# Five moves in the hand-written instruction order of a hybrid attention and MLP block on eight cores

## The chip, the cores and the metric

The kernel runs on one Trainium2 chip (trn2), as one program on 8 cores, each with its own 128 rows of the sequence. The time of a run is that of its slowest core, in device microseconds. The engines are called by the profile's names: PE is TensorE (PEld its weight loads), DVE is VectorE, ACT is ScalarE, POOL is GpSimd, SP is SyncE, which here issues nearly all DMA transfers.

## The reference, cut to what matters

All arrays are float32; there are 1024 tokens and 1024 columns, and one layer.

```python
h = rms_norm(x, g_mix)
z = h @ w_in        # columns: q | k | v  (branch A),  c_q | c_kv | k_rope  (branch B),  gate_A | gate_B
y_a = swa_sink_attention(q, k, v, ...)      # window of 2 chunks of 64, distance bias, sinks, QK norm
q = (rms_norm(c_q) @ w_uq)                  # 8 heads x 96 (64 plain + 32 rotary)
kv = (rms_norm(c_kv) @ w_ukv)               # 8 heads x (64 key + 64 value)
y_b = mla_attention(...)                    # all keys so far, QK norm, rotary on the last 32 columns
merged = sigmoid(gate_A) * (y_a @ w_branch_a) + sigmoid(gate_B) * (y_b @ w_branch_b)
x = x + merged @ w_out
x = x + square(relu(rms_norm(x) @ w_ff1)) @ w_ff2
```

## The kernel before, in words

Each core computes its own 128 output rows. Branch B needs the keys of all tokens, so every core also computes the latent c_kv, the rotary key and the scaled keys of all eight tiles of 128 tokens; tile 0 is its own, tile 1 the one before it, whose last 64 tokens (the halo) serve branch A.

The order of the work is written out by hand: each engine has one list of calls, and semaphores tie the lists together. An engine runs its list in order, so a call that waits holds up all behind it. SP loads everything in one list on one DMA queue; a load waits where its buffer must come free first.

Weights come in 106 units of 512 KB (0 to 7 for q, k, v and c_q, 8 and 9 for w_uq with 384 KB, 10 to 25 for the gates, then branches, output and MLP). A product in float32 is made of three passes in the fp32r format: `split_hi(u)` on ACT writes the rounded part w_hi, `split_lo(u)` on DVE the rest w_lo, and PE multiplies hi by hi, lo by hi and hi by lo (`unit`, L1280).

The first 105 us interleave these strands:

- Start. `clear` (L1779) zeroes the small tile `junk`, on which PE's eight `warm` matmuls (L1295) and ACT's first sine wait. DVE's `wckv_scale(0)` and `(1)` (L1784) wait for the two halves of w_first. PE then runs `z_tile(0)`, `(1)`, `(2)` (L1309), which also need the x tiles.
- Units 0 to 7, `qkc_unit` (L1280), give q in PSUM bank 4, c_q with k and v of the own tokens in bank 5, k and v of the halo in bank 6. When the last has run, DVE's `q_read` (L1817) copies the query bank, ACT's `cq_read` (L887) and `kva_read` (L891, L893) the others. PE's `kv_tile(0)` (L1332), the keys of tile 0, waits for q_read since it writes bank 4; `cq_transpose` waits for cq_read.
- `key_distance` on DVE (L1809 to L1811) makes the distances of branch A. They are first needed by `scores_a_bias(0)` and, through dist_ready, by `qb_read`.
- For each tile n: ACT's `x_square(n)` (L818) sums the squares of x, `z_read` and `z_squares` those of the latent; POOL's `token_scales(n)` (L748 to L758) makes the scales of the tokens; DVE's `latent_scale(n)` (L1885) uses them. ACT's `k_square(n)` (L851) and DVE's `key_sum(n)` (L1881) sum the squares of the keys; POOL's `key_scales(n)` (L764 and the power at L686) makes their scales; DVE's `key_scale(n)` (L1892) and `key_rope(n)` (L1915) apply them; PE's `key_transpose(n)` (L1289) turns the tile, and ACT's `kT_read(n)` (L858) stores it.
- POOL has one list: angles, rope tables, then token_scales and key_scales of tile 0 to 7 in turn, with the scales of the own tokens, the halo and the query between them.
- `score_gains` (L1835 to L1839) prepares two small gain columns that `qaT_read` needs.
- After `key_transpose(3)`, ACT stores it, loads the exponential's table, runs `z_read(6)`, `z_squares(6)`, `split_hi(19)` and `qT_read` (L941); PE's `scores_a(0)` (L1389) waits for qT_read.

After that come the heads of branch B, the branch products, the output product and the MLP, bound together by the same semaphores; the change doesn't touch their lists.

```python
            def q_read():
                dve.wait_ge(unit_used, U_UQ)
                dve.wait_ge(rope_ready, 2)
                dve.tensor_copy(q_nat[:, :, :].rearrange("p h c -> p (h c)"), PS[:, 4, :]).then_inc(q_copied, 1)
```

The functions that the diff touches are printed below; the lists themselves stand at the end of each engine's function.

Of the kernel before, what the change touches and what calls it, by code (L numbers as in the profile page):

```python
# [101 lines left out]
def build(nc, t):  # L102
    with ExitStack() as ctx:
# [695 lines left out]
        def _(act):  # L799
            def split_hi(u):  # L800

                s, w = SLOT[u], unit_width(u)
                if u == 0:
                    act.wait_ge(wckv_landed[0], 16)
                act.wait_ge(raw_landed[s], 16 * LOADS[u])
                if u >= HI_RING:
                    act.wait_ge(unit_used, u - HI_RING + 1)
                g = unit_gain(u)
                start = HALF if u == 0 else 0
                if u == 0:  # L810
                    act.activation(w_hi[0][:, 0:HALF], raw[s][:, 0:HALF], ACT.Copy, scale=g).then_inc(first_half_hi, 1)
                act.activation(w_hi[u % HI_RING][:, start:w], raw[s][:, start:w], ACT.Copy, scale=1.0 if g is None else g  # L812
                               ).then_inc(hi_done, 1)

            def x_square(n):

                act.wait_ge(x_nat_landed[n % 2], 16 * (n // 2 + 1))
                act.activation(x_nat[n % 2][:, :], x_nat[n % 2][:, :], ACT.Square, accum_out=x_ss[:, n:n + 1]  # L818
                               ).then_inc(x_squared, 1)
# [69 lines left out]
            def kva_read():  # L889
                act.wait_ge(unit_used, U_UQ)  # L890
                act.activation(kva_own[:, :, :, :].rearrange("p a h c -> p (a h c)"), PS[:, 5, 0:256], ACT.Copy  # L891
                               ).then_inc(kva_copied, 1)
                act.activation(kva_halo[:, :, :, :].rearrange("p a h c -> p (a h c)"), PS[0:HALO, 6, 0:256], ACT.Copy  # L893
                               ).then_inc(kva_copied, 1)
# [165 lines left out]
            split_hi(7)  # L1060
            wkv_high()
            split_hi(8)
            x_square(0)
            cq_read()
            kva_read()
            split_hi(9)
            cqT_high()
            k_square(0)
# [199 lines left out]
        def _(pe):  # L1268
# [43 lines left out]
            def ckv_transpose(n):  # L1312
                if n == 0:
                    pe.wait_ge(small_in, 16)
                pe.wait_ge(z_copied, n + 1)
                pe.wait_ge(z_ss_ready, 2 * (n + 1))
                transposes(lambda i: ckvT_at(n), [z_c[n % 3][:, 0:KV_RANK]], ckvT_done)
# [278 lines left out]
            ka_transpose()  # L1596
            kv_tile(4)
            ckv_transpose(5)
            key_transpose(3)
            z_tile(6)  # L1600
            kv_tile(5)
            qb_transpose()
            ckv_transpose(6)
# [147 lines left out]
        def _(dve):  # L1751
# [29 lines left out]
            def wckv_scale(i):  # L1781
                dve.wait_ge(wckv_landed[i], 16)
                w = w_first[:, 4 * CR * (1 - i):4 * CR * (2 - i)].rearrange("p (k c) -> p k c", c=CR)
                dve.tensor_tensor(w, w, spread(cols[:, G_MIX + 4 * i:G_MIX + 4 * i + 4].rearrange("p (k o) -> p k o", o=1), [P, 4, CR]),  # L1784
                                  ALU.mult).then_inc(wckv_ready, 1)
# [270 lines left out]
            def out_add(i):  # L2056
                s = OUT_PARTS[i]
                if i == 0:
# [2 lines left out]
                dve.scalar_tensor_tensor(out=x_own[:, s], in0=pair(6)[:, s], scalar=x2_var[:, :], in1=x_own[:, s],  # L2061
                                         op0=ALU.mult, op1=ALU.add).then_inc(out_ready, 1)

            wckv_scale(0)
            clear()
            wckv_scale(1)
            hT_low(0)
            hT_low(1)
# [10 lines left out]
            split_lo(7)  # L2079
            wkv_low()  # L2080
            wv_scale()
            key_distance()
            split_lo(8)
            q_read()
            cqT_low()
            latent_scale(0)
            key_sum(0)
# [22 lines left out]
            split_lo(15)  # L2110
            key_sum(3)
            key_rope(2)
            score_gains()
            key_scale(2)
            split_lo(16)
            ckvT_low(4)
            scale_own()
# [254 lines left out]
```

## Time and profile before

| what | value |
|---|---|
| median of 3 runs | 264.57 us (264.12 to 265.32) |
| the profiled execution | 265.32 us; its span on the slowest core, core 0, is 263.5 us |
| spans of the eight cores | 260.8 to 263.5 us |
| busy on core 0: PE, DVE, ACT, POOL | 248.9, 209.0, 197.2, 76.0 us |
| mean granted TensorE clock, core 0 | 0.950 |
| mean DMA rate | 256 GB/s |

The span runs from a core's first to its last instruction; the 1.8 us between it and the execution's own time lie around it. PE's busy time is that of a pipelined engine whose ends are modelled, so 94% does not mean that PE sets the end in every stage; the chain of waits tells that. POOL is busy in the first 100 us only. The profiled execution is the slowest of the three runs.

### The profile page before, as it was taken

The numbers are of one execution on the slowest core, as the hardware profiler recorded it, in microseconds if no ns is written. First come the engines' busy times: TensorE is split into PE (matmuls) and PEld (weight loads), VectorE is DVE, ScalarE is ACT, GpSimd is POOL, SyncE is SP. The second block draws the span as 40 slices with busy tenths as digits, with TensorE's granted clock in tenths as the row PEclk, the third lists the DMA queues.
The fourth block names the chain that finished last, engine by engine and source line by source line (L and its number), as shares of the span: only waits on it lengthen the run. The fifth ranks groups of instructions, "written<-read, shape, count | busy, mean of one in ns | idle before, by whom it ended". The sixth has DMA issues, their size and how long they took to land.

```text
span 263.5 us, 3758 instructions; the slowest of 8 cores (260.8 to 263.5 us)
## 1 busy us (share of the span) xinstructions
PE 248.9 (94%) x1292; PEld 208.6 (79%) x1292; DVE 209.0 (79%) x287; ACT 197.2 (75%) x291; POOL 76.0 (29%) x116
## 2 busy tenths in 40 slices
PE   2999979998999989999999999999999999999995
PEld 2988769886787858589998776888888888888883
DVE  1367759878787987996936999996979779999982
ACT  3286567986799866777684687899798989778760
POOL 0489858998898950000000000000000000000000
PEclk9998879988999999999999999998898899999999
DMA  6999999999619999596205799999999999992002
GB/s 174 286 332 334 311 319 344 323 317 335 215 47 281 313 336 371 155 271 241 80 2 164 225 313 310 343 333 340 330 317 333 321 326 342 321 355 116 1 0 80
DMA packets 19491, 67.56 MB, mean 256 GB/s; under 512 B 2440, under 2 KB 2954, under 8 KB 19342
## 3 DMA queue, kind: packets, MB, share of 16 engines
q1 hardware_dynamic: 19312, 67.32, 78.8%
q8 instruction: 10, 0.16, 0.3%
q14 instruction: 9, 0.07, 0.1%
q10 hardware_dynamic: 160, 0.00, 0.0%
HBM read 66.78 MB, written 0.52 MB: 255 GB/s over the span
## 4 chain that ended last, share of the span: by engine, by line
PE 58%; POOL 15%; DMA 9%; DVE 9%; issue 5%; ACT 2%; SPq 0%; DVEq 0%; POOLq 0%; ACTq 0%
PE PS L1280 37%; DMA x_nat<-in_x_tokens 8%; PE PS L1289 6%; PE PS L1484 5%; POOL k_scale L686 4%; PE PS L1463 4%; DVE w_lo L1768 4%; PE PS L1309 3%; POOL c_to_x L755 2%; POOL cx_ms L751 2%; PE PS L1295 1%; POOL cx_scale L686 1%; DMA w_first<-in_w_first 1%; POOL qk_scale L686 1%; POOL k_ms L764 1%
## 5 line engine op out<-in xcount | busy, mean ns | idle before, releaser
L1770 DVE SCALAR_TENSOR_TENSOR w_lo<-raw,w_first,w_hi 128x1024 fp32r<-128x1024 f32 (+1 forms) x57 | 71.0, 1277 | 10.8 <-ACT w_hi L812 10.7
L812 ACT ACTIVATE w_hi<-raw,w_first 128x1024 fp32r<-128x1024 f32 (+2 forms) x58 | 64.2, 1130 | 7.5 <-PE PS L1280 4.3
L1768 DVE TENSOR_TENSOR w_lo<-raw,w_hi 128x1024 fp32r<-128x1024 f32 x48 | 57.6, 1221 | 8.0 <-ACT w_hi L812 5.5
L812 ACT ACTIVATE w_hi<-raw 128x1024 fp32r<-128x1024 f32 x48 | 50.1, 1059 | 12.0 <-PE PS L1280 12.0
L1280 PE MATMUL PS<-w_hi,x2T_hi 128*128 128x512 f32 x64 | 21.6, 420 | 0.0
L1280 PE MATMUL PS<-w_lo,x2T_hi 128*128 128x512 f32 x64 | 21.2, 415 | 0.0
L1280 PE MATMUL PS<-w_hi,x2T_lo 128*128 128x512 f32 x64 | 21.1, 414 | 0.0
L1280 PE MATMUL PS<-w_hi,uT_hi 128*128 128x512 f32 x64 | 19.9, 392 | 0.0
L1280 PE MATMUL PS<-w_lo,uT_hi 128*128 128x512 f32 x64 | 19.7, 389 | 0.0
L1280 PE MATMUL PS<-w_hi,uT_lo 128*128 128x512 f32 x64 | 19.7, 389 | 0.0
L1309 PE MATMUL PS<-w_first,xT 128*128 128x160 f32 x128 | 19.6, 310 | 0.0
L1309 PEld LDWEIGHTS PS<-w_first,xT 128*128 128x128 f32 x128 | 18.8, 200 | 0.4 <-issue 0.4
L1280 PE MATMUL PS<-w_hi,hT_hi 128*128 128x512 f32 (+1 forms) x56 | 18.2, 420 | 0.0
L1280 PE MATMUL PS<-w_lo,hT_hi 128*128 128x512 f32 (+1 forms) x56 | 17.4, 403 | 0.2
L1280 PE MATMUL PS<-w_hi,hT_lo 128*128 128x512 f32 (+1 forms) x56 | 17.0, 398 | 0.0
L686 POOL TENSOR_TENSOR k_scale<-k_ms,minus_half 128x8 f32<-128x8 f32 x8 | 16.4, 2050 | 0.7
L1484 PE MATMUL PS<-pT,c_nat 128*128 128x128 f32 x128 | 15.6, 275 | 0.0
L1484 PEld LDWEIGHTS PS<-pT,c_nat 128*128 128x128 f32 x128 | 15.0, 192 | 0.7 <-issue 0.5
L1280 PEld LDWEIGHTS PS<-w_lo,x2T_hi 128*128 128x128 f32 x64 | 13.1, 205 | 2.8
L1280 PEld LDWEIGHTS PS<-w_hi,x2T_lo 128*128 128x128 f32 x64 | 13.1, 205 | 2.8
L1280 PEld LDWEIGHTS PS<-w_hi,x2T_hi 128*128 128x128 f32 x64 | 12.8, 205 | 2.8 <-DVE x2T_lo L2041 0.4
L1280 PEld LDWEIGHTS PS<-w_lo,uT_hi 128*128 128x128 f32 x64 | 12.0, 188 | 2.5
(248 smaller groups left out, 490.6 us busy)
## 6 DMA issues: line engine op xcount, KB each, us to landing
raw<-in_w SPq DMA_DIRECT2D x64, 512.0 KB, 7.0
raw<-in_wg SPq DMA_DIRECT2D x16, 512.0 KB, 14.0
raw<-in_wq SPq DMA_DIRECT2D x8, 512.0 KB, 13.4
x_nat<-in_x_tokens SPq DMA_DIRECT2D x8, 512.0 KB, 11.4
raw<-in_wo SPq DMA_DIRECT2D x8, 512.0 KB, 9.4
xT<-in_x_all SPq DMA_DIRECT2D x7, 512.0 KB, 12.8
raw<-in_wa SPq DMA_DIRECT2D x4, 512.0 KB, 12.2
raw<-in_wb SPq DMA_DIRECT2D x4, 512.0 KB, 14.9
```

The lines of the kernel that those rows point to most:

```text
L686: return pool.tensor_tensor(out, in_, minus_half[0:in_.shape[0], 0:in_.shape[1]], ALU.pow)
L751: then(pool.tensor_scalar(c_ms, c_ss[:, c], 1.0 / KV_RANK, x_eps[:, c], ALU.mult, ALU.add))
L755: pool.tensor_scalar(c_to_x[:, c], c_ms, cx_scale[:, n, 0:1], cx_scale[:, n, 1:2], ALU.mult, ALU.mult).then_inc(c_to_x_ready, 1)
L764: then(pool.tensor_scalar(k_ms[:, n, :], k_ss[:, n, :], 1.0 / QK, r_ms[:, c], ALU.mult, ALU.add))
L812: act.activation(w_hi[u % HI_RING][:, start:w], raw[s][:, start:w], ACT.Copy, scale=1.0 if g is None else g).then_inc(hi_done, 1)
L1280: ins = pe.matmul(out, sides[low_side], w[:, c], start=first and n == 0, stop=last and n == 2)
L1289: ins = pe.transpose(out_of(i), tile, ident[0:k, 0:k])
L1309: ins = pe.matmul(PS[:, z_bank(n), 0:CR], xT[n % 3][:, k, :], w_ckv[k], start=k == 0, stop=k == KD - 1)
L1463: ins = pe.matmul(out, q, k[:, c], start=i == 0, stop=i == len(products) - 1)
L1484: ins = pe.matmul(PS[:, 7, P * (h % 4):P * (h % 4 + 1)], c_nat[:, k, :], pT[h % 2][:, k, :], start=k == 0, stop=k == T - 1)
L1768: dve.tensor_tensor(w_lo[s][:, 0:w], raw[s][:, 0:w], hi, ALU.subtract).then_inc(unit_ready, 1)
L1770: dve.scalar_tensor_tensor(out=w_lo[s][:, 0:w], in0=raw[s][:, 0:w], scalar=g, in1=hi, op0=ALU.mult, op1=ALU.subtract).then_inc(unit_ready, 1)
```

## The change

Five moves of calls within their lists; no instruction is added, removed or resized.

```diff
@@ ACT
             split_hi(8)
-            x_square(0)
             cq_read()
             kva_read()
+            x_square(0)
             split_hi(9)
@@ PE
             ckv_transpose(5)
+            z_tile(6)
             key_transpose(3)
-            z_tile(6)
             kv_tile(5)
@@ DVE
+            clear()
             wckv_scale(0)
-            clear()
             wckv_scale(1)
@@
             wv_scale()
+            q_read()
+            split_lo(8)
             key_distance()
-            split_lo(8)
-            q_read()
             cqT_low()
@@
             key_rope(2)
+            key_scale(2)
             score_gains()
-            key_scale(2)
             split_lo(16)
```

On DVE, where units 0 to 7 end (rows L1770 are split_lo, L1817 is q_read, L1809 to L1811 key_distance):

```order
 L1798 SCALAR_TENSOR_TENSOR wk_lo<-wkv_raw,w_first,wk_hi 128x512
 L1803 TENSOR_SCALAR wv<-wkv_raw,w_first 128x512
+L1817 COPY q_nat<-PS 128x512
+L1770 SCALAR_TENSOR_TENSOR w_lo<-raw,w_first,w_hi 128x768
 L1809 CAST dist<-pos_key_i 128x192
 L1810 TENSOR_SCALAR dist<-dist,pos_c 128x192
 L1811 SCALAR_TENSOR_TENSOR dist<-dist 128x192
-L1770 SCALAR_TENSOR_TENSOR w_lo<-raw,w_first,w_hi 128x768
-L1817 COPY q_nat<-PS 128x512
 L1821 TENSOR_TENSOR cqT_lo<-PS,cqT_hi 128x256
```

The query bank is read ahead of unit 8's low part and of the distances, which stood before both.

On ACT, at the same place (L818 is x_square(0), L887 cq_read, L891 and L893 kva_read):

```order
 L883 ACTIVATE wk_hi<-wkv_raw,w_first 128x512
 L812 ACTIVATE w_hi<-raw,w_first 128x768
-L818 ACTIVATE x_nat,x_ss<-x_nat 128x1024
 L887 ACTIVATE cq_nat<-PS 128x256
 L891 ACTIVATE kva_own<-PS 128x256
 L893 ACTIVATE kva_halo<-PS 64x256
+L818 ACTIVATE x_nat,x_ss<-x_nat 128x1024
 L812 ACTIVATE w_hi<-raw,w_first 128x768
```

The square of x's tile 0 moves behind the three reads of PSUM.

On PE, behind the gates' first half (L1289 with k_nat is key_transpose(3), L1309 is z_tile(6), L1332 is kv_tile(5)):

```order
 L1289 MATMUL PS<-small,z_c 128x128
-L1289 MATMUL PS<-small,k_nat 96x128 x8
-L1309 MATMUL PS<-w_first,xT 128x160 x8
+L1309 MATMUL PS<-w_first,xT 128x160 x8
+L1289 MATMUL PS<-small,k_nat 96x128 x8
 L1332 MATMUL PS<-wk_hi,ckvT_hi 128x512
 L1332 MATMUL PS<-wk_lo,ckvT_hi 128x512
```

The eight latent matmuls of tile 6 now run ahead of the eight transposes of tile 3.

## Rows read from the trace of the kernel before

**Rows 1.** The page: the chain that ended last, by engine

```profile
PE 58%; POOL 15%; DMA 9%; DVE 9%; issue 5%; ACT 2%; SPq 0%; DVEq 0%; POOLq 0%; ACTq 0%
```

**Rows 2.** Timeline, core 0, POOL: start us, us, instruction, [idle before <-releaser]

```profile
33.46 0.62 POOL L748 TENSOR_SCALAR cx_ms<-x_ss 128x1 f32<-128x1 f32 x1 [0.86 <-ACT x_nat L818]
...
36.39 0.34 POOL L758 TENSOR_SCALAR r_ms<-r_ms,c_to_x 128x1 f32<-128x1 f32 x1
38.67 0.98 POOL L764 TENSOR_SCALAR k_ms<-k_ss,r_ms 128x8 f32<-128x8 f32 x1 [1.94 <-DVE k_ss L1881]
...
41.48 0.20 POOL L748 TENSOR_SCALAR cx_ms<-x_ss 128x1 f32<-128x1 f32 x1
...
97.36 0.28 POOL L764 TENSOR_SCALAR k_ms<-k_ss,r_ms 128x8 f32<-128x8 f32 x1 [2.01 <-DVE k_ss L1881]
```

**Rows 3.** Timeline, core 1, POOL: key_scales(0) and key_scales(7)

```profile
37.07 0.98 POOL L764 TENSOR_SCALAR k_ms<-k_ss,r_ms 128x8 f32<-128x8 f32 x1 [1.18 <-DVE k_ss L1881]
...
95.70 0.28 POOL L764 TENSOR_SCALAR k_ms<-k_ss,r_ms 128x8 f32<-128x8 f32 x1 [2.01 <-DVE k_ss L1881]
```

**Rows 4.** Timeline, core 7, POOL: token_scales(1)

```profile
40.78 0.19 POOL L748 TENSOR_SCALAR cx_ms<-x_ss 128x1 f32<-128x1 f32 x1 [0.65 <-ACT x_nat L818]
```

**Rows 5.** Spans and granted clocks of two cores

```profile
core 0: 263.5 us, clock 0.950
core 1: 261.8 us, clock 0.955
```

**Rows 6.** Timeline, core 0, all engines, where units 0 to 7 end

```profile
32.06 0.27 DVE L1809 CAST dist<-pos_key_i 128x192 f32<-128x192 int32 x1
32.15 1.06 ACT L818 ACTIVATE x_nat<-x_nat 128x1024 f32<-128x1024 f32 x1 [1.31 <-DMA x_nat<-in_x_tokens]
...
33.20 0.36 ACT L887 ACTIVATE cq_nat<-PS 128x256 f32<-128x256 f32 x1
...
33.95 0.68 DVE L1817 COPY q_nat<-PS 128x512 f32<-128x512 f32 x1
34.00 0.93 ACT L812 ACTIVATE w_hi<-raw,w_first 128x768 fp32r<-128x768 f32 x1
...
34.78 0.77 PE L1332 MATMUL PS<-wk_hi,ckvT_hi 128*128 128x512 f32 x1 [2.24 <-DVE q_nat L1817]
...
37.81 0.68 DVE L1881 TENSOR_REDUCE k_ss<-k_sq 128x8 f32<-128x512 f32 x1
...
38.89 1.06 ACT L818 ACTIVATE x_nat<-x_nat 128x1024 f32<-128x1024 f32 x1
```

**Rows 7.** Timeline, core 1, PE: kv_tile(0)

```profile
34.08 0.47 PE L1332 MATMUL PS<-wk_hi,ckvT_hi 128*128 128x512 f32 x1 [0.87 <-DVE q_nat L1817]
```

**Rows 8.** Core 0 by stretches: busy per engine, then PE's granted clock, DMA share, GB/s

```profile
36.00:37.00 1.00, 1.00 (x4) 0.76 (x3) 0.00 (x0) 0.14 (x1) 0.62 (x2) 0.50 0.89 324
```

**Rows 9.** Timeline, core 0: the start, and unit 4

```profile
5.06 3.78 PE L1295 MATMUL PS<-junk 128*128 128x128 f32 x16 [5.06 <-DVE junk L1779]
...
23.65 3.97 DVE L1770 SCALAR_TENSOR_TENSOR w_lo<-raw,w_first,w_hi 128x1024 fp32r<-128x1024 f32 x3 [1.50 <-ACT w_hi L812]
...
25.05 0.89 PE L1280 MATMUL PS<-w_lo,hT_hi 128*128 128x512 f32 x3
```

**Rows 10.** Timeline, core 0, PE: key_transpose(2)

```profile
60.25 1.23 PE L1289 MATMUL PS<-small,k_nat 128*96 128x128 f32 x8 [0.61 <-issue]
```

**Rows 11.** Timeline, core 0: key_transpose(3), z_tile(6) and behind them

```profile
68.50 1.05 PE L1289 MATMUL PS<-small,k_nat 128*96 128x128 f32 x8 [0.65 <-DVE k_nat L1915]
69.38 2.34 PE L1309 MATMUL PS<-w_first,xT 128*128 128x160 f32 x16
...
74.91 1.54 PE L1389 MATMUL PS<-kaT,qaT 66*128 66x192 f32 x8
```

**Rows 12.** Timeline, core 0: DVE's key_sum(5) and POOL's key_scales(5)

```profile
79.81 0.68 DVE L1881 TENSOR_REDUCE k_ss<-k_sq 128x8 f32<-128x512 f32 x1
...
82.06 0.27 POOL L764 TENSOR_SCALAR k_ms<-k_ss,r_ms 128x8 f32<-128x8 f32 x1
```

## The prediction

> **What bounds the kernel now.** I read the page's chain of waits first. It is PE for 58% of the span and POOL for 15% [rows 1]; in order of time POOL's share lies between 41 and 92 us, where the chain goes from one small POOL operation to the next. So I read POOL's own timeline there. On core 0 POOL begins token_scales(1) at 41.48 and key_scales(7) at 97.36, 55.88 us later [rows 2]. I then set the cores side by side. On core 1 key_scales(0) starts at 37.07 and key_scales(7) at 95.70, that is 58.63 us; on core 0 it is 38.67 to 97.36, 58.69 [rows 2, 3]. From there to the end of the span core 0 takes 263.5 - 97.36 = 166.14 us and core 1 261.8 - 95.70 = 166.10 [rows 2, 3, 5]. Two cores that differ by 1.7 us in span thus differ by 1.6 us already when POOL starts on the keys of tile 0, and by next to nothing after that. The reader is to see that **the start of POOL's chain sets the time**: whatever moves token_scales(1) moves the end one for one, and PE's own gaps in that stage are filled by waiting anyway. As a formula: span = start of token_scales(1) + 55.88 + 166.14, or + 222.0.
>
> What holds that start? POOL does token_scales(0) from 33.46 to 36.73, then sits idle 1.94 us until DVE's key_sum(0), which runs 37.81 to 38.49 [rows 2, 6]. Behind that stands PE's kv_tile(0), which starts at 34.78 after 2.24 us of idle time that q_read ended [rows 6]. PE had finished unit 7 at 34.78 - 2.24 = 32.54. Call this moment E. q_read started only at 33.95, since DVE was in key_distance from 32.06 and then in unit 8's low part [rows 6].
>
> **The change part by part.**
>
> *The query bank first.* q_read moves from 33.95 to E + 0.03 = 32.57 (estimate: core 1's kv_tile(0) starts 0.87 after its own E, of which 0.68 is the copy [rows 6, 7]). kv_tile(0) then starts near 32.54 + 0.87 = 33.41 instead of 34.78, 1.37 us earlier. Nothing is removed: key_distance and unit 8's low part, together the 1.9 us from 32.06 to 33.95 [rows 6], now run from 33.25 to 35.2, beside PE's kv_tile(0) and cq_transpose. Their readers are later: the low part of the latent query cannot start before ACT's copy, near 35.4 by the next part.
>
> *PE's clock.* In 36 to 37 us the granted clock is 0.50, the lower of its levels of 1.2 and 2.4 GHz [rows 8]; this follows the 2.24 us gap. On core 1, with a gap of 0.87, kv_tile(0)'s first matmul took 0.47 us against 0.77 on core 0 [rows 6, 7]. With the short gap I expect the higher level: some 0.3 us per matmul at most, over six of them under 1 us, which lets kv_tile(0) end sooner still.
>
> *The square behind the reads.* This is the part that works against the first. x_square(0) ran 32.15 to 33.30, before E was of any use to ACT [rows 6]. Now ACT waits for E: the three reads take 34.00 - 33.20 = 0.80, so they end at 33.37, and x_square(0) ends 1.15 later, at 34.52. POOL starts token_scales(0) 0.16 after that (33.30 to 33.46 before), at 34.68. It took 36.73 - 33.46 = 3.27 [rows 2], of which 0.43 is the first operation's 0.62 against the 0.19 of the same one later [rows 2, 4]. So POOL is done at 37.52 to 37.95. The key sum can come no earlier than about then: latent_scale(0) stands ahead of key_sum(0) on DVE and waits for a scale that POOL makes within token_scales(0), so with the sum's 0.68 and the 0.86 from its start to POOL's [rows 2, 6] both reach key_scales(0) at nearly the same moment. I take 38.0, just behind POOL's later end, against 38.67: **0.65 us earlier** on core 0, with the ends 0.5 and 1.0. The 1.37 us at PE are thus cut to half by ACT's list. x_nat's and x's next loads are issued up to 1.2 us later by SP, which waits for x_square(0); DMA is fully busy in these windows (share 0.89 in the one shown [rows 8]) and the loads ahead of them are still in flight, so this costs nothing; without that backlog it would cost the 1.2.
>
> token_scales(1) then starts 41.48 - 0.65 = 40.83 on core 0. x_square(1) allows it: it runs from 38.89, when its tile has landed, to 40.04 [rows 6]. On core 7 the tile lands later and POOL already waited for this square: 40.78 stays [rows 4].
>
> *The cores.* The metric is the slowest. Core 1 has E at 34.08 - 0.87 = 33.21 [rows 7] and gains nothing from q_read, which found DVE free; it pays for the square. By the same working, 38.0 + (33.21 - 32.54) = 38.67 for key_scales(0) against 37.07 [rows 3]; its token_scales(1) would come at 41.48, as late as the slowest core's now. What it gets back hangs on the next part.
>
> *The clear first.* The warm matmuls started at 5.06, released by the memset, and took 3.78 [rows 9]. Now they run from about 1, and z_tile(0) starts when w_first and x have landed. Up to 3.8 us are gained there, but unit 4 lands late: on core 0 DVE waited 1.50 us for its high part, and its low part, ready at 23.65 + 1.3 = 24.95, is used at 25.05 [rows 9]. So core 0's E moves by 0.1 us. Core 1 ran its PE stream some 0.7 us behind core 0, and had no such wait; I give its E 0.5 us back (between 0 and 0.7). Its token_scales(1) comes at 41.0.
>
> *key_scale(2) ahead of score_gains.* PE idled 0.61 us before key_transpose(2) at 60.25 [rows 10]. DVE's key_scale(2), ahead of the five small gain operations, ends that wait sooner. What is late next is the low part of unit 17, behind latent_scale(3), which waits for POOL. Worth 0 at the end; that cover is POOL's chain.
>
> *z_tile(6) ahead of key_transpose(3).* PE filled 67.85 to 68.50 with a wait [rows 11]. z_tile(6) takes it, 2.34 us less 0.2 of overlap, so key_transpose(3) starts at 70.0, 1.5 later. PE's own work is 0.65 ahead, but ACT is in between: kT_read(3), the table load, z_read(6), unit 19, qT_read all start 1.4 to 1.5 later, and scores_a(0) with them: 76.35 instead of 74.91 [rows 11]. DVE's bias and maximum follow, and key_sum(5), which ended at 80.49, ends near 81.9; POOL takes it up at 82.06 [rows 12]. The delay is 1.45, the room 1.57. If POOL comes 0.65 earlier and the strand that feeds it does too, this costs 0; if that strand is held by arrivals from memory, up to 0.5 leaks into the chain. I take 0 with an end of 0.5.
>
> **Sum.** Slowest token_scales(1) before 41.48; after, cores 0, 7 and 1 at 40.8, 40.8 and 41.0. I take 40.9: 40.9 + 222.0 = 262.9 against 263.5, that is -0.6 us. The profiled execution took 265.32, which would be 264.7; its time stands 0.75 above the median of 264.57. On the median: **264.0 us**.
>
> *A row and a rule.* On POOL the first operation of token_scales(0) took 0.62, the same one later 0.19 [rows 2, 4], while DVE ran a low part. The Trainium skill's page "SBUF — State Buffer", section "Who interferes with whom", says that a VectorE instruction with both inputs in SBUF locks out a GpSimd instruction that reads SBUF, and whichever starts first makes the other wait. By it, key_distance's last step, moved beside token_scales(0), would add about its own length, under 0.4 us, to POOL's start, so -0.2 instead of -0.6; the trace agrees that such stretching exists.
>
> **The rivals.**
>
> *A, the cancel.* The late square takes all that the early read gives: POOL's chain is stretched as on core 0 (3.27 and more) and core 1 gets nothing back from the clear. token_scales(1) at 41.5: 264.6. For it: core 1's row. Against: core 0's 1.94 us of idle POOL, which pays for a later start.
>
> *B, slower.* The swap at key_transpose(3) overtakes POOL's chain. Place: key_sum(5) on DVE. It decides from the point where that sum is later by more than 1.57 us against POOL. Price: the delay of 1.45 with none of the room used, since POOL's own 0.65 is spent and the following list of ACT keeps the order: up to 264.6 + 1.4 = 266.0. Against it: PE and ACT both had waits in that stretch, and the 1.45 comes out under the 1.57.
>
> *C, more.* The early start of PE helps all cores: E moves by 0.7 on the late ones, POOL's token_scales(0) meets no DVE operation (37.52), no swap cost: key_scales(0) 1.0 to 1.5 earlier, so 263.0.
>
> *D, nothing of it.* Each load of x lands when it lands; if x_square(1) is bound by its tile on most cores, as on core 7, the start stays within 0.3 of now: 264.4. That the moves don't take place is excluded by the order of instructions.
>
> **How the numbers follow.** A measurement of this kernel can tell about 0.5% (1.3 us) from no change. Forecast 0.45; A and D together 0.25; C 0.18; B 0.12. Only part of C passes 1.3 us faster; with the clock, which differs between executions, I give faster 0.20; B past 1.3 with some mishap, slower 0.11; the rest, 0.69, is within. The range takes the bounds of the sum (0.5 to 1.0 on core 0, 0.5 of leak) and reaches into C and B: 262.7 to 265.4.
>
> **What would show it.** In the changed profile: PE's idle time before kv_tile(0) about 0.9 us on all cores and no half-speed clock behind it; x_square(0) about 1.2 later and POOL's wait for the first key sum below 0.5 us; key_scales(0) near 38.0 on core 0; the warm matmuls at 1 us; key_transpose(3) behind z_tile(6), scores_a(0) 0.8 later or more, and POOL's chain still 55.9 us from token_scales(1) to key_scales(7). The forecast is wrong if that last distance changes by over 0.7 us, or if the slowest core's token_scales(1) is not between 40.3 and 41.5.

## The result

Over 20 runs each, side by side, the changed kernel takes 265.98 us (265.43 to 267.79) and the kernel before 265.16 us (264.12 to 266.28). The ratio is 1.0039, with a 95% interval of 1.0024 to 1.0055: slower by 0.8 us. The forecast of 264.0 us had the wrong sign, and its range of 262.7 to 265.4 missed. On one of the chips of the experiments, where most executions of the kernel before are granted less clock and take 274 us, the same change takes 262.8 us, 4.5% less; most of that is the clock's doing, and it is told below.

### The profile page after: what moved, and what is told of

Read it like the earlier page. It is cut to its first block, busy times and chain, and to the rows that moved or that the text cites. A ratio compares the mean times of both kernels' runs of the same rounds, so it can differ in the third digit from the quotient of the medians.

```text
span 265.1 us, 3758 instructions; the slowest of 8 cores (263.3 to 265.1 us)
## 1 busy us (share of the span) xinstructions
PE 250.0 (94%) x1292; PEld 208.3 (79%) x1292; DVE 209.0 (79%) x287; ACT 196.8 (74%) x291; POOL 77.8 (29%) x116
## 4 chain that ended last, share of the span: by engine, by line
PE 60%; POOL 18%; DVE 9%; issue 5%; ACT 3%; DMA 3%; SPq 1%; DVEq 0%; POOLq 0%; ACTq 0%
PE PS L1280 40%; PE PS L1289 6%; PE PS L1484 5%; PE PS L1463 4%; DVE w_lo L1768 3%; POOL k_scale L686 3%; DMA pos_i<-in_pos_cols 3%; POOL ang L708 2%; POOL ang L707 2%; PE PS L1309 2%; ACT w_hi L812 1%; POOL k_ms L764 1%; POOL cx_scale L686 1%; POOL r_ms L752 1%; POOL c_to_x L755 1%
## 5 line engine op out<-in xcount | busy, mean ns | idle before, releaser
L1770 DVE SCALAR_TENSOR_TENSOR w_lo<-raw,w_first,w_hi 128x1024 fp32r<-128x1024 f32 (+1 forms) x57 | 70.9, 1277 | 12.0 <-ACT w_hi L812 11.9
L1768 DVE TENSOR_TENSOR w_lo<-raw,w_hi 128x1024 fp32r<-128x1024 f32 x48 | 57.6, 1221 | 8.0 <-ACT w_hi L812 5.5
L1309 PE MATMUL PS<-w_first,xT 128*128 128x160 f32 x128 | 22.7, 340 | 3.0 <-DMA xT<-in_x_first 2.1
L1309 PEld LDWEIGHTS PS<-w_first,xT 128*128 128x128 f32 x128 | 21.4, 222 | 4.2 <-DVE w_first L1784 2.8
L1280 PE MATMUL PS<-w_hi,hT_hi 128*128 128x512 f32 (+1 forms) x56 | 17.6, 407 | 0.0
L1280 PE MATMUL PS<-w_hi,hT_lo 128*128 128x512 f32 (+1 forms) x56 | 16.3, 384 | 0.0
L1280 PEld LDWEIGHTS PS<-w_lo,hT_hi 128*128 128x128 f32 x56 | 10.1, 193 | 5.3 <-DVE w_lo L1770 3.1
```

Source lines behind the costliest of these rows:

```text
L1280: ins = pe.matmul(out, sides[low_side], w[:, c], start=first and n == 0, stop=last and n == 2)
L1309: ins = pe.matmul(PS[:, z_bank(n), 0:CR], xT[n % 3][:, k, :], w_ckv[k], start=k == 0, stop=k == KD - 1)
L1768: dve.tensor_tensor(w_lo[s][:, 0:w], raw[s][:, 0:w], hi, ALU.subtract).then_inc(unit_ready, 1)
L1770: dve.scalar_tensor_tensor(out=w_lo[s][:, 0:w], in0=raw[s][:, 0:w], scalar=g, in1=hi, op0=ALU.mult, op1=ALU.subtract).then_inc(unit_ready, 1)
```

## The profile after

The chain of waits, by engine, against [rows 1]: PE and POOL have both grown.

```profile
PE 60%; POOL 18%; DVE 9%; issue 5%; ACT 3%; DMA 3%; SPq 1%; DVEq 0%; POOLq 0%; ACTq 0%
```

Spans and granted clocks, the counterpart of [rows 5]. Core 1 was 1.7 us shorter than core 0; it is now the longest.

```profile
core 0: 263.8 us, clock 0.978
core 1: 265.1 us, clock 0.959
core 2: 265.1 us, clock 0.968
```

Timeline of core 0 (start us, us, instruction, [idle before <-releaser]), the counterpart of [rows 2, 6]:

```profile
33.30 0.47 PE L1332 MATMUL PS<-wk_hi,ckvT_hi 128*128 128x512 f32 x1 [0.88 <-DVE q_nat L1817]
...
34.57 0.19 POOL L748 TENSOR_SCALAR cx_ms<-x_ss 128x1 f32<-128x1 f32 x1 [1.93 <-ACT x_nat L818]
...
37.60 0.98 POOL L764 TENSOR_SCALAR k_ms<-k_ss,r_ms 128x8 f32<-128x8 f32 x1
...
40.42 0.19 POOL L748 TENSOR_SCALAR cx_ms<-x_ss 128x1 f32<-128x1 f32 x1
...
97.48 0.27 POOL L764 TENSOR_SCALAR k_ms<-k_ss,r_ms 128x8 f32<-128x8 f32 x1 [2.02 <-DVE k_ss L1881]
```

The start of POOL's chain did what was forecast, and more. kv_tile(0) waits 0.88 instead of 2.24 us and its first matmul takes 0.47 instead of 0.77, key_scales(0) has no wait left, and token_scales(1) is at 40.42 instead of 41.48. But key_scales(7) is no earlier: 97.48 against 97.36. **The stretch between them, 55.88 before, is 97.48 - 40.42 = 57.06.** It is 57.06 to 57.19 on all eight cores. Behind it, 263.8 - 97.48 = 166.3 us are left, as before.

Core 1, against [rows 3]:

```profile
41.93 0.19 POOL L748 TENSOR_SCALAR cx_ms<-x_ss 128x1 f32<-128x1 f32 x1
...
98.99 0.27 POOL L764 TENSOR_SCALAR k_ms<-k_ss,r_ms 128x8 f32<-128x8 f32 x1 [2.02 <-DVE k_ss L1881]
```

So the slowest token_scales(1) is at 41.93, where 40.9 was forecast. The sum of this execution is 41.93 + 57.06 + 166.1 = 265.1, against 41.48 + 55.88 + 166.14 = 263.5 before: +0.45 at the start, +1.18 in the stretch.

**Where the stretch grew.** Set side by side, POOL's operations differ in two places on core 0. From token_scales(3) to key_scales(3) it takes 6.00 instead of 5.50 us, from key_scales(4) to token_scales(5) 7.0 instead of 6.28; every other piece is equal within 0.1. First place: DVE's split_lo(16) (L1770) beside POOL's token_scales(3), core 0 before:

```profile
60.06 1.28 DVE L1770 SCALAR_TENSOR_TENSOR w_lo<-raw,w_first,w_hi 128x1024 fp32r<-128x1024 f32 x1
60.07 0.24 POOL L750 TENSOR_SCALAR x_eps<-cx_ms 128x1 f32<-128x1 f32 x1
60.40 1.07 POOL L751 TENSOR_SCALAR cx_ms<-c_ss,x_eps 128x1 f32<-128x1 f32 x1
61.57 0.82 POOL L752 TENSOR_SCALAR r_ms<-r_ss,x_eps 128x1 f32<-128x1 f32 x1
```

and after, with key_scale(2) ahead of score_gains:

```profile
58.98 1.27 DVE L1770 SCALAR_TENSOR_TENSOR w_lo<-raw,w_first,w_hi 128x1024 fp32r<-128x1024 f32 x1
59.02 1.31 POOL L750 TENSOR_SCALAR x_eps<-cx_ms 128x1 f32<-128x1 f32 x1
60.44 1.07 POOL L751 TENSOR_SCALAR cx_ms<-c_ss,x_eps 128x1 f32<-128x1 f32 x1
61.62 0.26 POOL L752 TENSOR_SCALAR r_ms<-r_ss,x_eps 128x1 f32<-128x1 f32 x1
```

These are operations on one element per lane, 0.2 to 0.3 us each. Beside split_lo one of them takes 1.3, and it ends within 0.1 of split_lo's end. Before, L750 got in at the very moment split_lo began, within 0.01 us, and L751 was held; now L750 comes 0.04 us behind and is held for 1.31, and L751 is held by the operations behind split_lo. The distance alone does not tell which one is held: on the same core of the changed kernel another L750, as far behind another split_lo, was not.

```profile
47.25 1.30 DVE L1770 SCALAR_TENSOR_TENSOR w_lo<-raw,w_first,w_hi 128x1024 fp32r<-128x1024 f32 x1 [0.77 <-ACT w_hi L812]
47.29 0.23 POOL L750 TENSOR_SCALAR x_eps<-cx_ms 128x1 f32<-128x1 f32 x1
```

Second place: split_lo(19) beside POOL's scales of the query, core 0 after:

```profile
74.18 0.26 POOL L770 TENSOR_SCALAR cq_eps<-cq_ss,x_eps 128x1 f32<-128x1 f32 x1
...
74.32 1.28 DVE L1770 SCALAR_TENSOR_TENSOR w_lo<-raw,w_first,w_hi 128x1024 fp32r<-128x1024 f32 x1 [1.28 <-ACT w_hi L812]
74.53 1.16 POOL L771 TENSOR_SCALAR cq_eps<-cq_eps 128x1 f32<-128x1 f32 x1
...
76.12 0.41 DVE L1915 TENSOR_TENSOR k_nat<-kr_rot,k_scale 128x256 f32<-128x256 f32 x1
76.14 1.93 POOL L686 TENSOR_TENSOR qb_scale<-qb_ss,minus_half 128x8 f32<-128x8 f32 x1
```

and core 0 before:

```profile
73.06 1.68 POOL L686 TENSOR_TENSOR k_scale<-k_ms,minus_half 128x8 f32<-128x8 f32 x1
...
73.80 1.28 DVE L1770 SCALAR_TENSOR_TENSOR w_lo<-raw,w_first,w_hi 128x1024 fp32r<-128x1024 f32 x1 [0.19 <-ACT w_hi L812]
...
76.24 1.67 POOL L686 TENSOR_TENSOR qb_scale<-qb_ss,minus_half 128x8 f32<-128x8 f32 x1
```

Before, this split_lo began while POOL was in its 1.68 us power operation, and neither lengthened the other; L770 took 0.47 and L771 0.23. From that power to the next it was 3.18 us, and is 3.64 now (72.50 to 76.14). The next power then takes 1.93 instead of 1.67, since it begins 0.02 behind DVE's L1915. So of the 0.7, 0.46 is at split_lo(19) and 0.26 behind it. The swap delays ACT's kT_read(3), hence the high part of unit 19, hence split_lo(19), which now meets the short operations behind the power, and all of DVE behind it.

**The start.** The warm matmuls begin at 1.07 or 1.08 on every core, but the matmuls of z_tile(0) to (2) have to wait for their data. Core 1 by stretches (columns as in [rows 8]), after:

```profile
6.00:8.00 2.00, 0.61 (x5) 0.36 (x3) 0.85 (x2) 0.16 (x1) 0.00 (x0) 0.97 0.94 261
8.00:10.00 2.00, 1.97 (x7) 1.98 (x8) 1.20 (x2) 0.47 (x1) 0.00 (x0) 0.50 0.88 280
...
16.00:18.00 2.00, 2.00 (x10) 1.96 (x9) 0.22 (x1) 1.16 (x7) 1.67 (x5) 0.50 1.00 342
18.00:20.00 2.00, 2.00 (x15) 1.96 (x14) 1.68 (x3) 2.00 (x4) 1.83 (x3) 0.97 1.08 359
```

PE is busy 0.61 of 2 us, and then works at 0.50 of its clock, the lower level, for some 10 us. Its end of unit 7, E, comes at 33.93 instead of 33.21. Core 5 does the same from 8 to 14 us; at the start of the kernel before, no core did. Core 2, as long as core 1 with 265.1 us, lost time in another way: its E came at 33.71 instead of 32.54. PE, core 2 after:

```profile
5.79 2.47 PE L1309 MATMUL PS<-w_first,xT 128*128 128x160 f32 x8 [0.94 <-DMA xT<-in_x_first]
```

On core 0 the same eight matmuls took 1.32. So PE ran at half rate on core 2 although the record of the clock says 1.00; on cores 3 and 4 they took 2.47 too.

## Experiments

Theory 1, the cause as I had it before the experiments: the stretch grows at the two places shown, each by its own move, because POOL and DVE hold each other up there; the reads are a gain of their own; the early clear brings the 0.50 clock on some cores. Rivals are named with each run. The chips of the experiments grant TensorE less than that of the result: in the kernel before, most cores have a mean clock of 0.88 and a span of 270 to 274 us; others keep 0.98 to 1.00 and take 258 to 261. Traces of edits with the old clear show what such a core does: it falls to 0.81 between 12 and 18 us and comes back to 1.00 at 170 to 180 us. Since the metric is the slowest core, I also give the **share of cores, over all runs of a kernel, with a mean clock above 0.95**.

**The parts alone** (one chip; before 275.47 us, 0 of 192 cores above 0.95).

```
e1:  clear ahead of wckv_scale(0)
e2:  q_read, split_lo(8), key_distance / cq_read, kva_read, x_square(0)
e3:  z_tile(6) ahead of key_transpose(3)
e4:  key_scale(2) ahead of score_gains
```

> The kernel before with only the clear put first. Theory 1 (the time is the slowest core's start of POOL's token_scales(1), plus a stretch that only the two moves at 58 and 68 us lengthen): the stretch from token_scales(1) to key_scales(7) stays at 55.9 us on all cores; the waits that now stand between the warm matmuls and the latent tiles let TensorE's granted clock fall to 0.50 on one or two cores, whose units 0 to 7 then end up to 1 us later; median 0 to 0.8 us above before. Theory 2 (all of the loss comes from the start, the stretch only reacts to its phase): the stretch itself grows, to about 57 us, and the median is 0.8 us or more above before.

> The kernel before with the query bank read first on VectorE and the square of tile 0 behind the three reads on ScalarE, nothing else. Theory 1: key_scales(0) starts 5.2 us after the end of unit 7 on every core, near 37.6 where that end is at 32.4, so 1.0 earlier than before on the slow cores; the stretch stays 55.9 us; median 0.3 to 0.8 us below before. Theory 2 (an earlier phase makes POOL lose its races for the port): stretch near 57 us, median 0 to 0.5 us above before.

> The kernel before with only z_tile(6) ahead of key_transpose(3). Theory 1: from key_scales(4) to token_scales(5) POOL takes 7.0 us instead of 6.3, all else of the stretch stays, median 0.5 to 0.9 us above before. Theory 2: the stretch stays 55.9 us, no change in the median.

> The kernel before with only key_scale(2) ahead of score_gains. Theory 1: token_scales(3) to key_scales(3) takes 6.0 us instead of 5.5, with the second small operation of token_scales(3) at 1.3 us instead of 0.24; median 0.3 to 0.6 us above before. Theory 2: the stretch stays 55.9 us, no change in the median.

e2: 274.33 us, ratio 0.9969 (0.995 to 0.9988), key_scales(0) at E + 5.18 on every core, faster as expected. Its stretch was 57.4 to 58.8 and not 55.9; at this clock there is no trace of the kernel before to set beside it. e3: 276.37, 1.0057 (1.0036 to 1.0078), slower as expected, but by another mechanism: key_scales(4) to token_scales(5) stayed 6.23. Core 0 of e3, POOL:

```profile
82.18 0.34 POOL L764 TENSOR_SCALAR k_ms<-k_ss,r_ms 128x8 f32<-128x8 f32 x1 [2.25 <-DVE k_ss L1881]
```

In e2 the same key_scales(5) starts at 80.25 without a wait. With the clock at 0.81 PE is late, and the swap's delay goes through key_sum(5), the place that the prediction's rival B named. e4: 275.27, 1.0013 (0.999 to 1.0035), not told from no change, where 0.3 to 0.6 us more were expected; the first place took 6.01 on five cores and 5.62 on three. e1: 277.77 with a single run of six at 262.12 and 32 of 48 cores above 0.95, so a mixture of two clocks and no ratio. In each of the other five runs two or four cores were at 0.87 to 0.89, and the slowest core, which is the metric, came out later than before. The stretch was 55.9 to 56.0 on the four cores of its trace at 1.00, as expected, and 57.2 to 57.6 on the others. That was the first sign that the clear does something to the clock for most of the length of the kernel.

**The change without one move** (another chip; before 273.9 us, 42 of 88 cores above 0.95).

```
e5:  the kernel before
e6:  -            z_tile(6)             e7:  -            key_scale(2)
     +            key_transpose(3)           +            score_gains
                  z_tile(6)                               key_scale(2)
e8:  score_gains: then(dve.memset(gqk_b[:, :], QK ** -0.5))  four times
```

> The kernel before, unedited, so that the runs beside it have a trace of the same chip to stand against. Theory 1 (the loss is made of work on POOL that is held up by DVE at two moved places, and of a lower granted clock at the start): from the start of token_scales(1) to that of key_scales(7) 55.1 to 56.1 us as in the trace shown, with 5.5 us from token_scales(3) to key_scales(3) and 6.2 to 6.3 from key_scales(4) to token_scales(5), if the granted clock outside the first 40 us is 1.00; if it is lower there, PE becomes late and both are longer by waits. Theory 2 (the loss comes from the order on PE, whatever POOL does) says nothing of this run alone.

> The changed kernel with z_tile(6) and key_transpose(3) put back in their old order. Theory 1: token_scales(3) to key_scales(3) stays 6.0 us as in the changed kernel, key_scales(4) to token_scales(5) goes from 7.0 back to 6.3 us, so the time is 0.7 us under the changed kernel's: 0.0 to +0.2% against the kernel before. Theory 2 (the +0.7 us there is not from the swap but follows from the earlier loss, that is POOL meets DVE's split_lo(19) at another moment because it comes 0.5 us later): 7.0 us stays, and the time with it, +0.4%.

> The changed kernel with score_gains back ahead of key_scale(2) on DVE. Theory 1: token_scales(3) to key_scales(3) goes from 6.0 back to 5.5 us, key_scales(4) to token_scales(5) is 7.0 (if the swap alone makes it) or 6.3 (if it takes both moves, since then DVE's split_lo(19) and POOL meet as before); the time is 0.5 us (or 1.2) under the changed kernel's, -0.1 to +0.2% against the kernel before. Theory 2 (the 0.5 us come from PE's or ACT's order after the earlier reads, not from this move): 6.0 us stays.

> The whole change, and score_gains writes its 128x1 constant four times instead of once, so that DVE's split_lo(16) starts some 0.35 us later: DVE does more work and nothing else moves. Theory 1 (who starts first): POOL's 128x1 multiply L750 of token_scales(3) starts before split_lo(16) and takes 0.2 us instead of 1.3, the held-up instruction is the next one, and token_scales(3) to key_scales(3) goes from 6.0 to 5.5 us; the time is 0.3 to 0.6 us under the changed kernel's although DVE has more to do. Theory 2 (the later split_lo or key_scale(2)'s place as such is the cause, or the overlap costs the same whoever starts first): 6.0 us or more, time the same or longer.

This chip gave 1.00 to all cores of all four profiled runs for most of the time, so they compare directly. In us:

| | tok3 to key3 | key4 to tok5 | stretch | median |
|---|---|---|---|---|
| e5, before | 5.50 to 5.57 | 6.24 to 6.29 | 55.1 to 56.1 | 273.9 (this execution 261.28) |
| e6, without swap | 6.01 | 6.24 to 6.29 | 56.3 to 56.5 | 262.36 |
| e7, without gains, seven cores | 5.50 | 6.95 to 7.01 | 56.4 to 56.9 | 262.39 |
| e8, padded gains | 6.02 | 6.95 to 7.01 | 57.0 to 57.3 | 263.04 |

e6 and e7 came out as Theory 1 has it, against their rivals: each move makes its own part, +0.5 and +0.7, and each of the two is 0.7 us under e8, the whole change with a pad. Core 6 of e7 is the odd one, and it shows how fine this is:

```profile
57.46 0.26 POOL L751 TENSOR_SCALAR cx_ms<-c_ss,x_eps 128x1 f32<-128x1 f32 x1
...
57.69 1.27 DVE L1770 SCALAR_TENSOR_TENSOR w_lo<-raw,w_first,w_hi 128x1024 fp32r<-128x1024 f32 x1
57.82 1.28 POOL L752 TENSOR_SCALAR r_ms<-r_ss,x_eps 128x1 f32<-128x1 f32 x1
```

There two short operations were past before split_lo(16) began. The piece took 5.21, 0.3 less; the stretch was 54.1, 2.4 under its neighbours, so most of its gain lies in other pieces. e8 missed its 5.5. Its rows, core 0:

```profile
58.93 0.23 POOL L750 TENSOR_SCALAR x_eps<-cx_ms 128x1 f32<-128x1 f32 x1
...
59.27 1.36 POOL L751 TENSOR_SCALAR cx_ms<-c_ss,x_eps 128x1 f32<-128x1 f32 x1
59.30 1.27 DVE L1770 SCALAR_TENSOR_TENSOR w_lo<-raw,w_first,w_hi 128x1024 fp32r<-128x1024 f32 x1
...
60.73 1.10 POOL L752 TENSOR_SCALAR r_ms<-r_ss,x_eps 128x1 f32<-128x1 f32 x1
```

L750 passed, as expected, but the next one was caught instead, and behind split_lo DVE goes on with three operations of q and kva that catch L752. L751 was caught although by the record it began 0.03 ahead of split_lo. From the start of token_scales(3) to POOL's next power it is 3.14 us (58.65 to 61.79) against 3.12 in the changed kernel (58.72 to 61.84), so letting L750 pass won nothing. Why L752 took 0.82 before and 1.10 here I have not settled.

**The clear, and the second place once more** (a third chip; before 274.73 us, 24 of 160 cores above 0.95).

```
e9:   the change, with  wckv_scale(0)  ahead of  clear()
e10:  -            split_lo(19)         e11:  -WARM = 8
      +            key_scale(4)               +WARM = 16
                   split_lo(19)
e12:  as e2
```

> The changed kernel with the clear back behind wckv_scale(0) on DVE. Theory 1: no core shows a granted clock of 0.50 between 6 and 18 us (before, and in three edits without the early clear, 0 of 32 cores did; with it 2 or 3 of 8 in five traces), the last core's E (end of unit 7) comes 0.3 to 1.5 us earlier than the changed kernel's 33.93 as against its median core's, and the stretch of token_scales(1) to key_scales(7) stays 57.1 us at a clock of 1.00. Time 0.3 to 0.8 us under the changed kernel's, if the chip is the quick one: 0.0 to +0.3% against before. Theory 2 (the early clear gives back about what it takes): the same time as the changed kernel, +0.4%.

> The whole change, and on DVE split_lo(19) comes one place later, behind the first instruction of key_scale(4); nothing else moves. Theory 1 (POOL's 128x8 multiply L771 is held up by split_lo(19), whose start the later kT_read(3) has put just ahead of it): L771 takes 0.2 us instead of 1.16 and key_scales(4) to token_scales(5) goes from 7.0 to 6.0 to 6.4 us; 0.6 to 0.9 us under the changed kernel's time, 0.0 to +0.2% against before on a quick chip. Theory 2 (the longer way is PE's: scores_a(0), k_square(5) or the order of units behind the swap): 7.0 us stays or grows, since unit 19 is now later on PE.

> The whole change with 16 matmuls on the cleared tile instead of 8, so that PE works on from 1.1 us until about 7 us and its gaps between 4.7 and 8 us are filled. Theory 1 (the 0.50 clock on some cores is granted because PE idles in these gaps, which the early clear made): no core, or at most one, shows 0.50 between 6 and 18 us, and the last core's E comes within 0.7 us of the median core's. Theory 2 (a clock step that has nothing to do with the gaps): 2 or 3 cores show 0.50 as before.

> Only the two moves of part two (query bank read ahead of distances, tile 0's square behind the two reads), against the kernel before, on the chip of this call. Theory 1: E as before, key_scales(0) at E + 5.18 on every core (before: E + 5.2 to 6.3), stretch 55.1 to 56.1 us where the clock is 1.00, so the slowest core is 0.2 to 1.1 us earlier: 0.9958 to 0.9992 of the time before. Theory 2 (the slowest core is set elsewhere): 0.9992 to 1.001.

e9: 275.68 us, 1.005 (1.0015 to 1.0085). No 0.50 at the start, as expected, but 12 of 80 cores above 0.95, and the time over the changed kernel's instead of under it. It also shows the second place at both clocks in one execution: cores 6 and 7, at 1.00, took 7.01 and 6.96 there and a stretch of 57.1; cores 0 to 5, at 0.88, took 6.2 there, waited elsewhere, and had 59.3 to 60.6.

e10: 263.43 us with 58 of 64 cores above 0.95; the ratio of 0.9575 (0.9546 to 0.9605) goes with the clear, since e9, on the same chip without it, has none of this. The second place hardly moved, 6.91. Core 0:

```profile
73.98 0.23 POOL L771 TENSOR_SCALAR cq_eps<-cq_eps 128x1 f32<-128x1 f32 x1
74.27 1.28 DVE L1770 SCALAR_TENSOR_TENSOR w_lo<-raw,w_first,w_hi 128x1024 fp32r<-128x1024 f32 x1
74.30 1.31 POOL L773 TENSOR_SCALAR qb_ss<-qb_ss,cq_eps 128x8 f32<-128x8 f32 x1
```

L771 is free, as expected, and its neighbour pays instead, having come 0.03 us late. The mechanism holds and its number does not: moving the long DVE operation by one place only chooses which short one is held. e11: 38 of 48 cores above 0.95, median 274.39; two cores showed 0.50 between 10 and 14 us, where none or one was expected. PE still had gaps, between 8 and 12 us now, so it tells little. e12: 274.2, 0.9977 (0.9945 to 1.0008), 14 of 96 cores above 0.95, not told from no change; key_scales(0) at E + 5.18 again.

**Does the gap make the clock?** (the chip of the first runs; before 274.14 us, 22 of 88 cores above 0.95). Open was whether PE's gaps at 5 to 12 us, or its early start, kept the cores from 0.81.

```
e13:  the clear and the two moves of the reads; swap and gains as before
e14:  the changed kernel
e15:  e13, WARM = 28
e16:  e2,  WARM = 0
```

> The clear first and the two moves of the reads, without the swap and with score_gains in its old place. Theory 1: stretch of token_scales(1) to key_scales(7) 55.1 to 56.1 us (5.5 and 6.3 us at the two places) at a clock of 1.00, E and the 0.50 on some cores as in the changed kernel; so 1.0 to 1.2 us under e14's time, and no slower than the kernel before where both run at 1.00. Theory 2 (the two moves pay back elsewhere what they cost): within 0.4 us of e14's time.

> The changed kernel, unedited, on the chip of this call. Theory 1 (the early clear's gaps keep most cores from the 0.81 clock where a chip would grant it): over 75% of its cores at a mean clock over 0.95 against under 50% for the kernel before; its quickest runs 262.3 to 263.5 us, the quickest of before, if it has any at 1.00 on all cores, 261.3 to 262.3. Theory 2 (chips differ, the kernels do not): the same share for both.

> As e13, with 28 matmuls on the cleared tile instead of 8, so that PE works from 1.1 us without a gap until about 9 us, when z_tile(0)'s data are there, and goes on from there as in the kernel before. Theory A (PE's gaps between 5 and 12 us make both the 0.50 on some cores and the 1.00 later): no core at 0.50 before 18 us, and the share of cores with a mean clock over 0.95 falls to that of the kernel before (under 50%). Theory B (the early start as such): the share stays over 75%.

> Only the two moves of the reads, clear in its old place, and no matmuls on the cleared tile at all: PE's first work is z_tile(0) at about 5.3 us, with gaps until about 12 us while its data land. Theory A (gaps): the share of cores with a mean clock over 0.95 is over 75%, as with the early clear, and one or more cores show 0.50 before 18 us. Theory B (early start): the share is that of the kernel before, under 50%. If PE runs at half clock from the start because nothing woke it, E is 1 us or more later.

| | median us (range) | ratio to before (95%) | cores above 0.95 |
|---|---|---|---|
| e13, clear and reads | 261.70 (261.19 to 261.81) | 0.951 (0.9449 to 0.957) | 48 of 48 |
| e14, the change | 262.76 (262.41 to 263.92) | 0.9553 (0.9494 to 0.9612) | 48 of 48 |
| e15, no gaps | 274.54 (273.17 to 275.08) | none | 42 of 64 |
| e16, late and no warm | 261.57 (261.15 to 262.12) | 0.9504 (0.9448 to 0.956) | 48 of 48 |

e13 is 1.06 us under e14, as Theory 1 has it, with a stretch of 55.9 to 56.0 against 57.1: that is the price of the two moves, measured by the time itself. e14 has no core at 0.88, where 66 of 88 of the kernel before are below 0.95. Core 0 of e15 (timeline of PE, then by stretches), and under it core 4 of the same execution:

```profile
1.08 8.55 PE L1295 MATMUL PS<-junk 128*128 128x128 f32 x56 [1.08 <-DVE junk L1779]
9.46 4.51 PE L1309 MATMUL PS<-w_first,xT 128*128 128x160 f32 x32
...
8.00:14.00 6.00, 6.00 (x49) 6.00 (x48) 1.97 (x3) 1.89 (x7) 3.84 (x7) 1.00 0.95 299
18.00:36.00 18.00, 17.00 (x77) 14.10 (x76) 12.45 (x15) 11.68 (x18) 14.71 (x22) 0.81 1.00 319
100.00:200.00 100.00, 99.37 (x513) 84.13 (x512) 76.83 (x93) 70.25 (x90) 0.54 (x1) 0.86 0.68 218
```

```profile
18.00:36.00 18.00, 15.43 (x79) 12.36 (x78) 12.49 (x15) 11.63 (x18) 14.80 (x23) 1.00 0.99 334
100.00:200.00 100.00, 98.74 (x555) 81.46 (x554) 86.15 (x101) 79.01 (x99) 0.00 (x0) 1.00 0.79 256
```

```profile
core 3: 271.3 us, clock 0.889
core 4: 259.8 us, clock 1.000
```

With the gaps filled the early start is kept, and the time is back at 274.5: in every one of its eight runs two or four cores were at 0.89, so no ratio is taken. But its share, 42 of 64, is neither the under 50% of Theory A nor the over 75% of Theory B, and lies above the 22 of 88 of the kernel before, although PE starts four us earlier and never idles. Neither theory came out. e16 has neither the early start nor the warm matmuls, and no core at 0.81. Its first work, core 0:

```profile
5.22 2.47 PE L1309 MATMUL PS<-w_first,xT 128*128 128x160 f32 x8 [5.22 <-DMA xT<-in_x_first]
8.56 2.47 PE L1309 MATMUL PS<-w_first,xT 128*128 128x160 f32 x8 [0.87 <-DMA xT<-in_x_first]
```

Eight matmuls take 2.47 us, against 1.25 to 1.32 in e11: PE runs at half rate here although the record of the clock says 1.00, so the 0.50 that was expected in the record did not show. Core 2 had no gap at all:

```profile
5.85 7.42 PE L1309 MATMUL PS<-w_first,xT 128*128 128x160 f32 x32 [5.85 <-DMA xT<-in_x_first]
```

These 32 took 4.51 to 4.57 us in e15. So core 2 had neither gap nor early start, and kept 1.00. Its half rate does not set it apart either: in the kernel before the same 32 took 5.50 us on core 0 and 5.79 on core 1, against that 4.51, again under a recorded 1.00. Theory A foretold e16's share and is not the cause, or not all of it.

## Why the prediction was wrong

*The chain that sets the time: right as a chain, not as a constant.* The remainder behind key_scales(7) stayed at 166.1 us on core 1, so all the growth lies in the start and the stretch. The constant failed: the stretch was taken as 55.88 on every core and under every order, but in the trace of the kernel before it runs from 55.11 us on core 5 to 56.12 on core 7, and only cores 0 and 1 had been compared.

*The reads: right in kind, under-sized.* The gap of 0.87 to 0.88, the full clock behind it and the later square came as written. On core 0 key_scales(0) came 1.07 earlier, where 0.65 was taken and 1.0 was the end of the range: E was 0.12 earlier, and token_scales(0) was met by no DVE operation that held it (34.57 to 37.49, 2.92 instead of 3.27), so that POOL was done at the early end of what the working gave. On core 1 the late square cost 1.33 (E + 3.86 before, E + 5.19 after), where the working had 1.6. The rule of the Trainium skill's "SBUF — State Buffer", section "Who interferes with whom", weighed there, made no difference at that place: key_distance's last step ran from 34.63 to 34.99, and L750 beside it took its 0.24.

*"The cover is POOL's chain", so score_gains is worth 0: this step failed.* The cover is no cover when a DVE operation that slides with the move lands on the chain itself. Measured: +0.5.

*The swap, cost 0 with an end of 0.5: this step failed.* scores_a(0) came 35.01 us behind token_scales(1) on core 0, and 33.94 in e6, which has all but the swap; so the swap's own delay is 1.07, not 1.45. (On the clock of core 0 it was 75.43 against 74.91, since the reads had moved all forward.) key_sum(5) stayed in time, with 1.19 us of room instead of 1.57, so the guarded place was safe at this clock. The cost came through split_lo(19), of which the prediction said only that unit 19 starts 1.4 to 1.5 later, and through the power behind it. Measured: +0.7. At a clock of 0.81, e3 shows the guarded place taking the loss after all.

*The clear, worth 0.5 on core 1: wrong sign.* Core 1's E came 0.72 later, with 10 us at 0.50, and core 2's 1.17 later, with a PE at half rate that the record does not show. No run has the change without the clear on the chip of the result, so that the clear is the cause there is argued from the start of the traces. I had looked at where the low part of unit 4 lands, and not at what PE does while it waits.

The sum, step by step: the start of the chain was to move by -0.6 and moved by +0.45 in the profiled executions, the stretch was to stay and grew by 1.18. In the medians the growth of 0.8 less the 1.2 of the stretch leaves an estimated -0.4 for the start. Both of the prediction's own alarms went off: the stretch changed by more than 0.7, and the slowest token_scales(1), at 41.93, was past 41.5.

The prediction had the right rule in hand. The Trainium skill, "SBUF — State Buffer", section "Who interferes with whom", says that a VectorE instruction with two SBUF inputs and a GpSimd one that reads SBUF exclude each other, and that issue order decides. The traces agree that the two get in each other's way: split_lo reads raw and w_hi, and holds 128x1 operations for up to 1.36 us. They agree on the order only in part. The power of 1.68 that had started ahead of split_lo was not lengthened, but neither was that split_lo, 1.28 us as alone; and e8's L751 was held though its record begins 0.03 ahead, a distance at the edge of what these records can tell. The prediction applied the rule at the one place where the change put a DVE operation beside POOL by name, and not to the operations that slide in time because something ahead of them moved.

## What to carry to other kernels

If a chain of tiny POOL operations sets the time, list every long two-input DVE operation that falls beside it, with the distance in us, before and after the edit; a shift of 0.03 us went with a cost of 0.5 here, and in both tries (e8, e10) moving the long one passed the loss to a neighbour. A wait that is filled early in the kernel cannot be judged by its own length: look at the granted clock of all cores behind it, check it against the time of like matmuls, and time such a change on more than one chip. More cores at the full clock are worth nothing to the slowest: e1, e11 and e15 had 66 to 79% of them there and took 274 to 278 us.

## What the runs showed of the hardware

**What PE does in its first 12 us went with its clock up to 170 us and more.** Counted over all runs of the experiments, mean clock above 0.95: kernels with the late clear and 8 warm matmuls 124 of 960 cores (before alone 96 of 536); with the early clear and 8, 330 of 360; early and 16, 38 of 48; early and 28, 42 of 64; none, 48 of 48. Nothing else differs behind 15 us but the orders tested above. A core that fell to 0.81 in 12 to 18 us stayed at it until 170 to 180 us and paid 11 to 13 us; one that did not, ran at 1.00 although PE was just as busy (98.7 of 100 us in 100 to 200). The chip drifts as well: the same one gave the kernel before 0 of 192 cores above 0.95 in the first runs and 22 of 88 in the last, so the comparison is firmest between runs taken together (e9 with 12 of 80 against e10 with 58 of 64; before with 22 of 88 against e14 and e16 with 48 of 48). What it is in those microseconds these runs do not settle. On the chip of the result the cores of both kernels came back from 0.81 within some 15 us (core 0 before: 0.81 from 20 to 32 us, mean 0.950), so there was little to save.

The Trainium skill, "TensorE: Matmul & The Clock Gate", section "Seeing it yourself", describes a peak-current limit of 13/16 of the clock, that is 0.81, which takes a whole die once three of its cores run dense matmuls and holds while the load lasts. The level agrees. The rest agrees in part: cores of one die often differed (e9: core 5 at 0.885, core 6 at 1.000), in pairs; the same dense load ran at 1.00 behind other first 12 us; and e15's core 0 was back at 1.00 in 180 to 230 us with PE busy for 49.6 of the 50.

**In the changed kernel the 0.50 clock came after gaps of 1.42 us (core 1) and 2.49 us (core 5), and not on every core that had them.** Core 0 had as little work between 6 and 8 us (0.58 of 2) as core 1 (0.61), and a gap of 2.44 us, and kept 1.00; its next eight matmuls took 1.33.

**The record of the clock can say 1.00 while PE runs at half rate.** Eight matmuls of 128x160 took 2.47 us at the start of e16's core 0 and of the changed kernel's core 2, against 1.25 to 1.33 in e11 and on the changed kernel's core 0, all under a recorded 1.00.

**Beside split_lo, tiny POOL operations were held, and split_lo was not.** In the rows shown it takes 1.27 to 1.30 us whichever began first, and POOL's operations of 0.2 to 0.3 us up to 1.36.

**The best version tried.** e13, the clear and the reads, was under the changed kernel by 1.06 us on one chip and under the kernel before by 4.9%. On the chip of the result it was not run; from the terms measured there I estimate the stretch's 1.2 us less than the change, some 264.8 us, just under before. e16, the reads with no warm matmuls, took 261.57 us beside e13's 261.70 on the same chip.
